# A scan's levels brought out of PSUM by one copy of both results, with new orders for TensorE, ScalarE and VectorE

### What is the reference?

```python
def step(state, inp):                      # one position; forward, and backward with other parameters
    r_t, w_t, k_t, v_t, kk_t, a_t = inp
    sa = einsum('bhvk,bhk->bhv', state, kk_t)
    state = state * w_t - sa[..., None] * (kk_t * a_t) + v_t[..., None] * k_t
    return state, einsum('bhvk,bhk->bhv', state, r_t)

logit_w = w0 + tanh(xw) @ w_up             # once for each direction
w = exp(-0.606531 * sigmoid(logit_w));  a = sigmoid(a0 + xa @ a_up);  kd = k * (1 + (a - 1) * k_a)
```

### Which lines change?

G and V of a level get neighbouring PSUM banks and are brought out by one ScalarE activation of 128x1024, behind `level_v`; semaphores `g_done` and `g_left` go, and `level_x` and `residual` wait for `v_left`. At level 0 the one result is copied into G. On TensorE `scores` (slot 4) and `run_s` (slot 5) go behind the first half tile, `turn_k` goes from behind `level_v` to behind `level_x` of slot 2, and the half tile of slot 2 goes from the first gap to the second. The copies of a segment's last tile go one slot earlier and behind the level's copy. The backward direction's low-rank products, rates, logits and sums go up to four slots earlier, and its keys and removal go on VectorE from ahead of the last step's first state update to behind it.

```diff
@@ -326,7 +326,8 @@
         proj = [sc.ps(f"proj{n}") for n in range(2)]
         small = sc.ps("small")
         ring = [sc.ps(f"ring{n}", (P, 2, UN, C)) for n in range(2)]
-        pg = [sc.ps(f"pg{n}", (P, 2, UN, C)) for n in range(2)]
+        pgv = sc.ps("pg", (P, 2, 2, UN, C))
+        pg = [pgv[:, n] for n in range(2)]
         pq = sc.ps("pq", (P, UN, C))
         const_in, par_in, lst_in, r_in, zeroed, dve_own, act_own = sc.sems("const_in par_in lst_in r_in zeroed dve_own act_own")
         hT_in = [sc.sem(f"hT_in{n}") for n in range(2)]
@@ -335,11 +336,11 @@
             "proj_done raw_full raw_free shifted xwa_hi_done xwa_lo_done")
         k_used, sg_done, kd_mixed, sq_done, floored, unit_done, sm_done, sm_read, ready = sc.sems(
             "k_used sg_done kd_mixed sq_done floored unit_done sm_done sm_read ready")
-        removed, logged = sc.sems("removed logged")
+        removed, logged, summed = sc.sems("removed logged summed")
         exps, decayed_done, raised_done = sc.sems("exps decayed raised")
         scored, ab_left, ak_left, nh_done, nl_done = sc.sems("scored ab_left ak_left nh_done nl_done")
         vb_turned, k_turned, vt_left, kt_left, bt_left = sc.sems("vb_turned k_turned vt_left kt_left bt_left")
-        x_done, x_left, g_done, g_left, v_done, v_left = sc.sems("x_done x_left g_done g_left v_done v_left")
+        x_done, x_left, v_done, v_left = sc.sems("x_done x_left v_done v_left")
         res_done, res_left, dv_done, inv_done = sc.sems("res_done res_left dv_done inv_done")
         sx_done, sx_left, su_done, su_left, ss_done, s_placed = sc.sems("sx_done sx_left su_done su_left ss_done s_placed")
         consts = [(ones, "ones"), (keep, "keep"), (idn, "ident"), (ids, "idents"), (mA, "maskA_far"),
@@ -363,17 +364,18 @@
 
         def small_index(one, n, kind):
             if one == FAR + 1:
-                return 6 * NSEG + n
+                return 6 * NSEG + BACK.index(n)
             return 6 * one + SMALL.index((kind, n))
 
         HALVES = [(at + LV * step, gap) for step in range(PER_SEG) for at, gap in
-                  ((0, 0), (1, 0), (1, 1), (2, 0), (3, 0), (3, 1), (4, 0), (5, 0), (5, 1))]
-        RAW_AT = [HALVES[2 * j + 1][0] + 1 for j in range(NS - 1)] + [13]
+                  ((0, 0), (1, 0), (1, 1), (2, 1), (3, 0), (3, 1), (4, 0), (5, 0), (5, 1))]
+        RAW_AT = [HALVES[2 * j + 1][0] + 1 for j in range(NS - 1)]
         SHIFT_AT = (2, 4, 4, 6, 7, 8, 10, 12, 13)
         SMALL = [("lora", 0), ("lora", 2), ("norm", 0), ("lora", 1), ("lora", 3), ("norm", 1)]
-        LORA_AT, NORM_AT, BACK_AT = (4, 7, 5, 8), (6, 9), 13
+        LORA_AT, NORM_AT, BACK_AT = (4, 7, 5, 8), (6, 9), (10, 15, 11, 16)
+        BACK = [0, 2, 1, 3]
         TANH_AT, SQUARE_AT, SCAN_AT, MIX_AT = 3, (5, 5, 7, 8), (6, 7), 10
-        SPLIT_AT, SPLIT_LO_AT, LOG_AT, ROOT_AT, KEYS_AT = 5, 9, 11, 12, 13
+        SPLIT_AT, SPLIT_LO_AT, LOG_AT, ROOT_AT, LAST_AT, KEYS_AT = 5, 9, 11, 12, 12, 13
         LAST_SLOT = {s: KEYS_AT + 1 if s < FAR else 18 for s in range(NSEG)}
 
 
@@ -455,7 +457,7 @@
                 m = small_index(one, n, "lora")
                 act.wait_ge(sm_done, m + 1)
                 if one > FAR:
-                    act.wait_ge(removed, NSEG)
+                    act.wait_ge(removed if n % 2 else summed, NSEG if n % 2 else 2 * NSEG)
                 col = (P_W0, P_A0)[n % 2]
                 for q in range(2):
                     h = n // 2 * 2 + q
@@ -481,31 +483,40 @@
                                                scale=par[:, one, h, P_KA:P_KA + 1], bias=par_rest[:, one, h, P_KA:P_KA + 1])
                 ins.then_inc(kd_mixed, 1)
 
+            def projected(s, j):
+                n = NS * s + j
+                act.wait_ge(proj_done, n + 1)
+                after(act, raw_free, n - NR + 1)
+                nc.scalar.activation(raw[n % NR][:, :], proj[n % 2][:, 0:SEGW], ACT.Copy, scale=1 / WS)
+                name, h = (SHARED + EXTRA)[j]
+                if name == "wa":
+                    after(act, xwa_lo_done, s)
+                    dst, mu = wa[:, :], MU_WA
+                elif name == "k":
+                    after(act, k_used, s)
+                    dst, mu = K[:, h, :], h * NPC + MU_K
+                elif name == "r":
+                    dst, mu = own_t[:, O_R, h, :], h * NPC + MU_R
+                else:
+                    dst, mu = dest(F_V, s)[:, h, :], h * NPC + MU_V
+                copy(dst, proj[n % 2][:, 1:OWN + 1], raw_full, rest[:, mu:mu + 1])
+
+            def last_tile(slot):
+                for s, i in pieces(slot):
+                    if i == LAST_AT:
+                        projected(s, NS - 1)
+
             def early(s, i):
                 if s == FAR and R_AT - 2 <= i < R_AT - 2 + HP:
                     split_r(i - R_AT + 2)
-                if i in RAW_AT or R_AT < i <= R_AT + HP:
-                    j = RAW_AT.index(i) if i in RAW_AT else NS + i - 1 - R_AT
-                    n = NS * s + j
-                    act.wait_ge(proj_done, n + 1)
-                    after(act, raw_free, n - NR + 1)
-                    nc.scalar.activation(raw[n % NR][:, :], proj[n % 2][:, 0:SEGW], ACT.Copy, scale=1 / WS)
-                    name, h = (SHARED + EXTRA)[j]
-                    if name == "wa":
-                        after(act, xwa_lo_done, s)
-                        dst, mu = wa[:, :], MU_WA
-                    elif name == "k":
-                        after(act, k_used, s)
-                        dst, mu = K[:, h, :], h * NPC + MU_K
-                    elif name == "r":
-                        dst, mu = own_t[:, O_R, h, :], h * NPC + MU_R
-                    else:
-                        dst, mu = dest(F_V, s)[:, h, :], h * NPC + MU_V
-                    copy(dst, proj[n % 2][:, 1:OWN + 1], raw_full, rest[:, mu:mu + 1])
+                if i in RAW_AT:
+                    projected(s, RAW_AT.index(i))
+                if R_AT < i <= R_AT + HP:
+                    projected(s, NS + i - 1 - R_AT)
                 if i - 1 in LORA_AT:
                     rates(s, LORA_AT.index(i - 1))
-                if s == FAR and BACK_AT < i <= BACK_AT + HP:
-                    rates(FAR + 1, i - BACK_AT - 1)
+                if s == FAR and i - 1 in BACK_AT:
+                    rates(FAR + 1, BACK_AT.index(i - 1))
 
             def late(s, i):
                 if i == SPLIT_AT and s + 1 < NSET:
@@ -531,8 +542,9 @@
                 if i == ROOT_AT:
                     act.wait_ge(logged, s + 1)
                     nc.scalar.activation(norm_of(s), norm_of(s), ACT.Exp, scale=-0.5).then_inc(unit_done, 1)
-                if s == FAR and i == BACK_AT + HP + 1:
+                if s == FAR and i - 1 == BACK_AT[2]:
                     decay_logits(FAR + 1, slice(0, 4))
+                if s == FAR and i - 1 == BACK_AT[3]:
                     mixed_rates(FAR + 1)
 
             def before_level(slot):
@@ -578,13 +590,13 @@
 
             def level(k, l):
 
-                if l:
-                    act.wait_ge(g_done, (LV - 1) * k + l)
-                    copy(GV[k % 2][:, 0], whole(pg[0]), g_left)
-                elif k >= 2:
+                if l == 0 and k >= 2:
                     act.wait_ge(res_done, k - 1)
                 act.wait_ge(v_done, LV * k + l + 1)
-                copy(GV[k % 2][:, min(l, 1)], whole(pg[1]), v_left)
+                if l:
+                    copy(whole(GV[k % 2]), whole(pgv), v_left)
+                else:
+                    copy(GV[k % 2][:, 0], whole(pg[1]), v_left)
 
             def split_w(j):
                 act.wait_ge(w_in[j % NF], 16 * (j // NF + 1))
@@ -599,6 +611,7 @@
                     split_w(slot + W_AHEAD)
                 before_level(slot)
                 behind_level(slot)
+                last_tile(slot)
             act.wait_ge(zeroed, N_ZERO)
             decays(0)
             for k in range(NSTEP):
@@ -663,6 +677,7 @@
                 own.link(nc.vector.tensor_tensor_scan(
                     out=flat(dest(F_CUM, one)[:, heads])[:, backward], data0=keep[:, 0:n],
                     data1=flat(sg[:, heads, :])[:, backward], initial=0.0, op0=ALU.mult, op1=ALU.add))
+                nc.vector.sem_inc(summed, 1)
 
             def mixed_keys(one):
 
@@ -724,10 +739,8 @@
                 if i == KEYS_AT + 1:
                     removal(s)
                     nc.vector.sem_inc(removed, 1)
-                if s == FAR and i == BACK_AT + HP + 1:
+                if s == FAR and i - 1 == BACK_AT[1]:
                     decay_sums(FAR + 1, 0)
-                    mixed_keys(FAR + 1)
-                    removal(FAR + 1)
 
             def beside(slot):
                 for s, i in pieces(slot):
@@ -875,10 +888,11 @@
                     beside(slot)
             residual(NSTEP - 1)
             correct(NSTEP - 1)
-            floors_of(AHEAD + LV * NSTEP)
             beside(AHEAD + LV * NSTEP)
-            for x in range(2):
-                run_s(NSTEP - 1, x)
```

(27 more changed lines are left out.)

### What did one profiled run look like?

How to read it: one execution, slowest core, us unless ns; L and a number is a source line. 1 busy time by engine, 2 the same in 40 slices (tenths; PEclk the granted TensorE clock), 3 DMA queues, 4 the chain that set the end, 5 groups by cost and what they waited for, 6 DMA issues and landing times. The chain is left out here.

```text
span 934.0 us, 33137 instructions; the slowest of 8 cores (924.5 to 934.0 us)
## 1 busy us (share of the span) xinstructions
PE 811.2 (87%) x14872; PEld 650.8 (70%) x14872; DVE 611.7 (65%) x982; ACT 571.6 (61%) x1056; POOL 1.8 (0%) x15
## 2 busy tenths in 40 slices
PE   2557979999989989999999857998978789999996
PEld 2555757877878777778877646787766377777774
DVE  3975467777777767786877656656553856555554
ACT  6846657777777777877878733644434654444442
POOL 0000000000000000000000000000000000000000
PEclk9768989999999999999999878999998979999999
DMA  8982101001010010100003006310203576555521
GB/s 257 331 236 94 58 2 60 4 14 48 4 60 3 15 48 3 59 5 14 4 3 93 3 2 199 113 48 2 93 4 113 182 253 220 204 203 203 204 91 46
DMA packets 20092, 83.93 MB, mean 90 GB/s; under 512 B 3136, under 2 KB 3776, under 8 KB 15600
## 3 DMA queue, kind: packets, MB, share of 16 engines
q1 hardware_dynamic: 19952, 81.82, 26.4%
HBM read 74.42 MB, written 7.39 MB: 88 GB/s over the span
## 5 line engine op out<-in xcount | busy, mean ns | idle before, releaser
L899 PE MATMUL far_proj<-all_hT,far_w_hi 128*128 128x258 f16 x1216 | 217.4, 280 | 16.5 <-DVE far_w_lo L824 8.6
L899 PE MATMUL far_proj<-all_hT,far_w_lo 128*128 128x258 f16 x608 | 169.0, 278 | 0.7 <-issue 0.7
L899 PEld LDWEIGHTS far_proj<-all_hT,far_w_hi 128*128 128x128 f16 x1216 | 110.1, 99 | 41.1 <-DVE far_w_lo L824 8.8
L445 ACT ACTIVATE far_GV<-far_pg 128x512 f16<-128x512 f32 x154 | 84.5, 597 | 88.0 <-PE far_pg L277 88.0
L809 DVE TENSOR_TENSOR far_X<-far_pg,far_maskL 128x512 f16<-128x512 f32 x70 | 48.3, 690 | 52.4 <-PE far_pg L277 51.3
L899 PEld LDWEIGHTS far_proj<-all_hT,far_w_lo 128*128 128x128 f16 x608 | 59.9, 98 | 10.1
L2108 ACT ACTIVATE ffn_sig<-ffn_g 128x256 f32<-128x256 f32 x22 | 8.5, 385 | 72.4 <-PE ffn_u L2172 72.4
L1247 ACT ACTIVATE own_GV<-own_pg 128x512 f16<-128x512 f32 x44 | 24.1, 595 | 44.2 <-PE own_pg L277 44.2
L253 PE MATMUL n_t<-n_ident,n_xn 128*128 128x128 f32 (+1 forms) x136 | 25.7, 375 | 28.5 <-DVE n_xn L223 16.4
L277 PEld LDWEIGHTS far_pg<-far_GV,far_Nh 64*64 64x64 f16 x1344 | 34.4, 109 | 19.6 <-issue 18.1
L277 PE MATMUL far_pg<-far_GV,far_Nh 64*64 64x64 f16 x1344 | 43.5, 196 | 3.5 <-issue 3.0
(11 more groups left out here) (324 smaller groups left out, 2276.0 us busy)
## 6 DMA issues: line engine op xcount, KB each, us to landing
all_arrays<-w_in SPq DMA_DIRECT2D x23, 512.0 KB, 6.6
n_x<-x SPq DMA_DIRECT2D x16, 512.0 KB, 7.9
all_ffn_st_gu<-w_gu SPq DMA_DIRECT2D x8, 1024.0 KB, 5.2
all_arrays<-w_gu SPq DMA_DIRECT2D x7, 1024.0 KB, 5.4
ffn_st_gu<-w_gu SPq DMA_DIRECT2D x7, 1024.0 KB, 5.2
s_hT<-n_hT SPq DMA_DIRECT2D x6, 1032.0 KB, 8.6
all_hT<-s_hT SPq DMA_DIRECT2D x6, 1032.0 KB, 6.3
all_ffn_st_d<-w_down SPq DMA_DIRECT2D x8, 512.0 KB, 5.9
```

What stands on the lines that cost most here:

```text
L445: nc.scalar.activation(dst, src, ACT.Copy, scale=scale).then_inc(sem, 1)
L899: ins = nc.tensor.matmul(proj[n % 2][:, 0:SEGW], w[:, place, k, :], hT[s % 2][:, h, k, :], start=(k == 0 and t == 0), stop=(k == KT - 1 an ...
```

### How fast was the old version?

| | before |
|---|---|
| time, median of 3 runs | 937.03 us (935.17 to 938.73) |
| the profiled execution's own time, its span | 935.79 us, 934.0 us |
| spans of the 8 cores | 924.5 to 934.0 us, the slowest is core 7 |
| busy over the span: TensorE, VectorE, ScalarE | 811.2, 611.7, 571.6 us |
| TensorE busy in 160:210, 210:260, ... 460:510 (50 us each) | 48.6, 47.7, 46.7, 45.5, 48.3, 48.3, 47.9 us |
| TensorE busy in 510:560, granted clock | 36.3 us, 0.82 |
| half a tile on TensorE (timeline, from 408.42 us to the next level at 409.85 us) | 1.43 us |
| ScalarE, backward logits and rates (timeline, 543.69 to 546.72 us) | 1.06 and 2.08 us |

### What was predicted before the run?

TensorE was taken to set the time in the foreign scan's 14 steps. Waits won, single copy, late ScalarE and scan's end summed as -9.5 + 3.5 + 2 - 3.3 = -7.3 us: 929.7 us, between 923 and 938.

### Did it help?

Change in run time: -0.51%.

The changed kernel took 934.09 us against 938.63 us (medians of 5 runs each). The ratio is 0.9949 with a 95% interval of 0.9930 to 0.9968: 4.5 us less by the medians and 4.8 us by the ratio, where 7.3 us less was forecast; the time lies in the range. In some executions, here one of the five of the changed kernel with 1,002 us, the four cores of a die show a lower granted clock and the time is longer; ratios are taken without these.

A forecast was written before the change was run, and what follows sets the result against it.

The forecast's parts named there:

- The scan's end: End of the foreign scan: work moved from ahead of the state update gives 2.3 us on VectorE, perhaps 1 us on ScalarE.
- The waits won by the new orders: TensorE's waits in the foreign scan for copies of Z (4.0 us) and KB (3.5 us) go; scaled to 14 steps, 9.5 us.
- The cost of the single copy: Behind level 4 of every second step the next level waits some 0.5 us more, 3.5 us; late ScalarE perhaps 2 us.
- late copies: ScalarE arriving late in the scan, where slack falls from 0.8 to 0.2 us, may cost another 2 us.
- the sum for the levels: Foreign scan's levels: 9.5 us of waits won, against 3.5 us behind level 4 and 2 us for late ScalarE.
- the term of 9.5 us: TensorE's waits for Z and KB, 4.0 and 3.5 us between 160 and 500 us, scaled from 11 steps to 14.
- The way to the other side: All 14 steps: results waited for behind five later levels, about 0.2 us each; 14 us lost against 9 won, 941 us.

### Why was the prediction right in direction and too large in size?

**The main cause.** What the kernel gained for certain is the end of the foreign scan. VectorE used to run the backward direction's sums, keys and removal, 4.7 us, ahead of the last step's first state update, whose product had been ready for about 2 us; and ScalarE ran logits and rates ahead of the copy of Xs (what `run_x` gives and `run_u` reads), which this product hangs on. Moved earlier, and the keys and removal into the shadow of the next products, they leave the stretch from the last residual to the last state update at 13.3 us where it was 16.2 us: 2.9 us, the same to 0.1 us in the median of every trace that has this edit. With this part of the change alone the kernel took 935.6 us, ratio 0.9951 of before (0.9931 to 0.9970); the whole change gave 0.9949 (0.9930 to 0.9968) and 0.9944 when timed again.

**The scan's end: right.** The prediction said 2.3 us for VectorE and perhaps 1 us for ScalarE. It was 2.9 us, as read off the traces: about 2 us by which the update had stood behind its product, 0.7 us of waiting for Xs, and 0.2 us in the product itself. The prediction had no term, though, for what the moved work costs where it lands: step 12, which now holds two of the backward direction's low-rank products and their Tanh, grew from 31.0 us by 1.3 us with the end alone, by 1.8 us in the first trace of the changed kernel and by 0.9 us when timed again (medians of the cores).

**The waits won by the new orders: they went, but the sum was too large.** The prediction took TensorE's waits for the copies of Z (ahead of the state product) and of KB (ahead of the scores), 7.5 us between 160 and 500 us, scaled them to 9.5 us, and counted them as won. Three things were missed. First, that window already held them all but one: the only one outside it, before the scan's last products, is for Z in step 12, 0.8 us, and over steps 0 to 12 they make 8.2 us (mean of the cores). Second, a part came back in another place. With the new orders and two copies, which is the change without its single copy, the waits for the copy of Xs grew from 1.5 to 3.4 us in steps 1 to 11. ScalarE works almost without a gap for 10.7 us from level 4 of an even step to the copy of Xs in the next, and TensorE, past the wait for Z sooner, reaches that copy too early. Third, in odd steps the slot in which k is turned grew by 0.2 us. Together this leaves about 5 us. Measured is a scan of 425.2 us with the new orders, two copies and the new end, against 430.8 us with the new end alone: 5.6 us, and 4 us by the ratios (0.9908 against 0.9951).

**The cost of the single copy: right in sign and, behind level 4, in place.** Forecast were 3.5 us behind level 4 of every second step. In the traces that slot grew from 3.89 to 4.57 us in the six even steps from 0 to 10, 4.1 us; in step 12 it is 4.64 us with one copy or two, as a backward product now stands there. Forecast were also 2 us for late copies. The copy of Xs does come 0.33 us later in odd steps than before, but the new orders cause that: with two copies it comes 0.82 us later. Between the changed kernel and the one with two copies lie 5 to 6 us of scan and 3.4 to 3.9 us by the ratios (0.9908 against 0.9944 and 0.9949). In the old orders it cost more: with the single copy alone the kernel took 948.8 us, ratio 1.0075.

**The step that failed** is thus the sum for the levels, -9.5 + 5.5 = -4.0 us, and in it the term of 9.5 us: new orders and single copy together, without the new end, gave 2.7 us by the ratio (0.9971, 0.9961 to 0.9981) and 1.4 us of scan in the traces. Steps 10 and 11 together fell from 58.11 to 57.99 us only, and with two copies to 57.51 us. The single copy took back most of what the orders had won.

**The way to the other side** (every level waiting 0.2 us for its results) did not come as a whole: in steps 10 and 11, behind levels 3 and 5, and behind levels 1 and 2 of the even one, slots are as long as before or shorter. The half tile of 1.43 us covers the copy of 1.02 us there. New waits for the masked X did appear, six of up to 0.2 us, 1.2 us in all between 160 and 500 us.

The Trainium skill, Perfetto Trace Analysis, "Optimizing Scalar/DVE Operations", says that larger operations can raise throughput "if the engine is saturated", and that where an engine isn't, but causes bubbles on others, breaking instructions up may let work complete sooner. The traces agree: ScalarE was busy for 61% of the span, and splitting the copy again took 0.63 us off an even step.

What is not settled: how much of the change's last part is lost again in step 12, and whether the levels gave 1.4 us or 2.7 us. Putting the backward direction's second low-rank product and its Tanh one slot later, behind the Exp, took the table load from ahead of a level's copy and gave 935.6 us against 935.9 us, which decides nothing. That the end alone gave 4.6 us by the ratio and 2.6 us of scan in its trace is no contradiction: the trace of before is of an execution 4.4 us faster than the median beside which the end alone was timed (935.79 against 940.15 us), and the other trace only 0.7 us faster than its own.

### What carries over to other kernels?

Joining two evictions into one is worth what the engine saves, here 0.07 us, only where that engine is the bound; it moves the first result's release to the end of the second, here by 0.68 us, and that needs a filler at least as long behind every place where it is waited for. Write the order of an in-order engine so that work nobody waits for stands behind the short operation on the chain: such exchanges on VectorE and ScalarE at a stage's end gave 2.9 us here. When waits are counted as a gain, look at which other engine works without a gap next to them, since the wait may only move on to its next result; scale a wait by where it occurs and not by time; and give the work that is moved a term in the slot where it lands.

### What was not expected of the hardware?

ScalarE's copy out of two neighbouring PSUM banks in one instruction took 1.02 us for 128x1024, and two of 128x512 back to back 1.09 us: the banks' border costs nothing that shows. A table load took 1.28 us, and the next activation began 0.01 to 0.02 us after its end (510.03 + 1.28, then 511.32 us). The Trainium skill, ScalarE: Activation LUTs, "What ACT_TABLE_LOAD costs", gives 1,283 ns for the load, and the trace agrees; to this it adds a drain of 1,380 ns, 2.66 us in all, and that part doesn't show in these rows, where the load starts 0.02 us behind the activation ahead (508.97 + 1.04, then 510.03 us).
